# Hybrid attention block: gate vector summed during groups 0 to 3, output projection by row blocks

### What is the reference?

```python
shift, scale, gate = jnp.split(jax.nn.silu(c) @ w_ada[layer] + b_ada[layer], 3, axis=-1)
h = _layernorm(x) * (1.0 + scale[:, None]) + shift[:, None]
proj = h @ w_in[layer]                      # 1024 -> 4104 columns
ya = _diff_attention(...)                   # 4 heads of two maps, width 512
yb = _forgetting_attention(...)             # 8 heads, width 512
y = jnp.concatenate([ya * jax.nn.silu(ag), yb * jax.nn.silu(bg)], axis=-1) @ w_out[layer]
x = _layernorm_affine(DEEPNORM_ALPHA * x + gate[:, None] * y, ln_g[layer], ln_b[layer])
```

### What was edited?

The gate vector is now summed in sixteen steps of one row slab's half (128 x 512, 256 KB): one step at the end of group 0 and five in each of the groups 1, 2 and 3. One buffer takes the loads (`gate_w`, in group slabs 4 and 5 of `y_t`), so each load waits for the step before; the sums stand in slabs 6 and 7. In groups 2 and 4 four matmuls with a column of ones turn each half into columns, the bias is added there, and eight 128 x 128 matmuls against the identity spread it over the partitions at the end. The output projection does all of row block 0 first and then row block 1 by column halves, so that the norm of block 0 stands beside the matmuls of block 1. The rests of w_out's first four slabs are VectorE's, the other four GpSimd's. Own x goes to `k_t`, and it and the last two rows are loaded as soon as the slabs of w_out are under way. Both row blocks' norms end on VectorE alone, with the subtraction of the mean ahead of the reciprocal deviation.

```diff
-        gate_w = [w_raw[:, i].rearrange("p k n -> p (k n)") for i in (2, 1)]
-        gate_sum, gate_b = late_w_hi[:, 1, :], k_t[:, 0:DM]
-        x_own_sb = [wo_raw(rt) for rt in range(2)]
-        gain_b, bias_b = wo_raw(2), wo_raw(3)
+        gate_w = y_t[:, GROUPS - 4:GROUPS - 2, :].rearrange("p g q -> p (g q)")
+        gate_sum = y_t[:, GROUPS - 2:GROUPS, :].rearrange("p g q -> p (g q)")
+        gate_b = late_w_hi[:, 1, :]
+        x_own_sb = [halves(k_t[:, rt * DM:(rt + 1) * DM]) for rt in range(2)]
+        gain_b, bias_b = (halves(w_raw[:, i].rearrange("p k n -> p (k n)")) for i in (2, 1))
...
         def wo_lo_on_dve(n):
-            return n % HALF < 2
+            return n < HALF
...
+            def load_gate(n):
+                half, k = divmod(n, KT)
+                if n:
+                    sp.wait_ge(gate_acc, n)
+                else:
+                    sp.wait_ge(xt_done, 2 * KT)
+                sp.dma_start(gate_w, w_gate[k, :, half * CH:(half + 1) * CH]).then_inc(gate_w_in, 16)
+            for b in range(2, 7):
                 load_block(b)
-            def load_gate(k):
-                if k < 2:
-                    sp.wait_ge(proj_done, job("QG"[k], GROUPS - 1) + 1)
-                else:
-                    sp.wait_ge(gate_acc, k - 1)
-                sp.dma_start(gate_w[k % 2], w_gate[k]).then_inc(gate_w_in[k % 2], 16)
+            load_gate(0)
+            load_block(7)
+            load_block(8)
+            for g in range(1, 4):
+                n = 5 * (g - 1) + 1
+                load_gate(n)
+                load_gate(n + 1)
+                load_block(4 * g + 5)
+                load_gate(n + 2)
+                load_block(4 * g + 6)
+                load_gate(n + 3)
+                load_block(4 * g + 7)
+                load_gate(n + 4)
+                load_block(4 * g + 8)
+            for b in range(21, 4 * GROUPS):
+                load_block(b)
             def load_wo(n):
                 sp.dma_start(wo_raw(n), halves(w_out[n * P:(n + 1) * P, :])).then_inc(wo_in[n], 16)
-            load_gate(0)
             sp.wait_ge(proj_done, job("G", GROUPS - 1) + 1)
             for n in range(HALF):
                 load_wo(n)
-            load_gate(1)
-            sp.wait_ge(s_done, NTT * GROUPS)
-            sp.dma_start(gate_b, b_gate.partition_broadcast(P)).then_inc(rows_in, 16)
             sp.wait_ge(proj_done, job("V", GROUPS - 1, 1) + 1)
             for n in range(HALF, GROUPS):
                 load_wo(n)
-            for k in range(2, KT):
-                load_gate(k)
-            for n in range(HALF):
-                sp.wait_ge(*wo_split(n))
+            sp.wait_ge(s_done, NTT * GROUPS)
+            for rt in range(2):
+                sp.dma_start(x_own_sb[rt], halves(x_own[rt * P:(rt + 1) * P, :])).then_inc(rows_in, 16)
             for dst, row in ((gain_b, ln_g), (bias_b, ln_b)):
                 sp.dma_start(dst, halves(row.partition_broadcast(P))).then_inc(rows_in, 16)
             for rt in range(2):
-                sp.dma_start(x_own_sb[rt], halves(x_own[rt * P:(rt + 1) * P, :])).then_inc(rows_in, 16)
-            for hf in range(2):
-                for rt in range(2):
+                for hf in range(2):
                     sp.wait_ge(z_done[rt], hf + 1)
                     cols = slice(hf * CH, (hf + 1) * CH)
                     sp.dma_start(out[rt * P:(rt + 1) * P, cols], z_out[rt][:, hf, :]).then_inc(stored, 16)
...
-            pool.wait_ge(rows_in, 80)
-            for hf in range(2):
-                part = z_out[0][:, hf, :]
-                pool.wait_ge(z_unit, hf + 1)
-                pool.tensor_tensor(part, part, gain_b[:, hf, :], ALU.mult).then_inc(gain_done, 1)
-                pool.wait_ge(gain_done, hf + 1)
-                pool.tensor_tensor(part, part, bias_b[:, hf, :], ALU.add).then_inc(z_done[0], 1)
...
+            for hf in range(2):
+                u = use("GA", 0, hf)
+                act.wait_ge(misc_done, u + 1)
+                act.activation(gate_b[:, hf * CH:(hf + 1) * CH], misc[u % 2][:, :], ACT.Copy).then_inc(gate_row, 1)
             for rt in range(2):
                 act.wait_ge(end_var, rt + 1)
                 act.activation(newton[:, 0:1], mean_var[:, rt, 1:2], ACT.Ln, bias=eps[:, 0:1]).then_inc(end_ln, 1)
                 act.wait_ge(end_ln, rt + 1)
                 act.activation(rstd[:, rt:rt + 1], newton[:, 0:1], ACT.Exp, scale=-0.5).then_inc(end_rstd, 1)
-                if rt == 0:
-                    act.wait_ge(end_norm, 1)
-                    for hf in range(2):
-                        act.activation(z_out[0][:, hf, :], z_out[0][:, hf, :], ACT.Identity, scale=rstd[:, 0:1], bias=mean_rstd[:, 0:1]).then_inc(z_unit, 1)
...
             def split_wo_lo(n):
                 dve.wait_ge(wo_hi_done, n + 1)
-                dve.wait_ge(proj_done, len(JOBS))
+                dve.wait_ge(proj_done, job("V", GROUPS - 1, 2) + 1)
                 dve.tensor_tensor(wo_lo(n), wo_raw(n), wo_hi(n).bitcast(F32), ALU.subtract).then_inc(wo_ready_d, 1)
-            def add_gate(k):
-                dve.wait_ge(gate_w_in[k % 2], 16 * (k // 2 + 1))
+            def add_gate(n):
+                half, k = divmod(n, KT)
+                dve.wait_ge(gate_w_in, 16 * (n + 1))
+                if n:
+                    dve.wait_ge(gate_acc, n)
                 if k:
-                    dve.wait_ge(gate_acc, k)
-                    ins = dve.scalar_tensor_tensor(gate_sum, gate_w[k % 2], silu_c[:, k:k + 1], gate_sum, ALU.mult, ALU.add)
+                    ins = dve.scalar_tensor_tensor(gate_sum, gate_w, silu_c[:, k:k + 1], gate_sum, ALU.mult, ALU.add)
                 else:
-                    dve.wait_ge(proj_done, job("G", GROUPS - 1) + 1)
-                    ins = dve.tensor_scalar(gate_sum, gate_w[k % 2], silu_c[:, k:k + 1], None, ALU.mult)
+                    ins = dve.tensor_scalar(gate_sum, gate_w, silu_c[:, k:k + 1], None, ALU.mult)
                 ins.then_inc(gate_acc, 1)
+            def take_gate_columns(half):
+                u = use("GC", half)
+                at = slice(half * TPC, (half + 1) * TPC)
+                dve.wait_ge(misc_done, u + 1)
+                dve.tensor_tensor(gate_col[:, at], misc[u % 2][:, 0:TPC], gate_bias[:, at], ALU.add).then_inc(gate_cols, 1)
             for g in range(GROUPS - 1):
+                step = 5 * (g - 1) + 1 if 1 <= g <= 3 else None
                 mask_and_max(g)
                 take_v(g, 0)
                 take_max(g)
                 if 1 <= g <= A_HEADS:
                     take_squares(g - 1)
+                if step:
+                    add_gate(step)
                 subtract_max(g, range(6))
                 take_v(g, 1)
                 subtract_max(g, range(6, 11))
                 take_v(g, 2)
                 subtract_max(g, range(11, NTT))
+                if step:
+                    add_gate(step + 1)
                 split_w_lo(block_of("K", g + 1))
                 take_v(g, 3)
                 if g == 0:
@@ -1186,9 +1202,19 @@
                 elif g <= A_HEADS:
                     normalize_head(g - 1)
                 silu_gate(g)
+                if g in (2, 4):
+                    take_gate_columns((g - 2) // 2)
+                if step:
+                    add_gate(step + 2)
+                    add_gate(step + 3)
                 finish_group(g)
                 if g == 0:
+                    split_w_lo(block_of("V", g + 1))
                     decay_columns()
+                    add_gate(0)
+                    continue
+                if step:
+                    add_gate(step + 4)
                 split_w_lo(block_of("V", g + 1))
@@ -1196,35 +1222,25 @@
             mask_and_max(g)
             take_v(g, 0)
             take_max(g)
-            add_gate(0)
             subtract_max(g, range(6))
             take_v(g, 1)
             subtract_max(g, range(6, 11))
             take_v(g, 2)
             subtract_max(g, range(11, NTT))
+            split_wo_lo(0)
             silu_gate(g)
             take_v(g, 3)
-            split_wo_lo(0)
-            add_gate(1)
             split_wo_lo(1)
             split_y_lo(0)
             split_y_lo(1)
-            add_gate(2)
+            split_wo_lo(2)
             split_y_lo(2)
-            finish_group(g)
-            add_gate(3)
-            split_wo_lo(HALF)
-            split_wo_lo(HALF + 1)
+            split_wo_lo(3)
             for n in range(3, GROUPS - 1):
                 split_y_lo(n)
-                add_gate(n + 1)
+            finish_group(g)
             split_y_lo(GROUPS - 1)
-            dve.wait_ge(rows_in, 80)
-            for hf in range(2):
-                u = use("GA", 0, hf)
-                dve.wait_ge(misc_done, u + 1)
-                half = gate_b[:, hf * CH:(hf + 1) * CH]
-                dve.tensor_tensor(half, half, misc[u % 2][:, :], ALU.add).then_inc(gate_row, 1)
+            dve.wait_ge(rows_in, 64)
             dve.wait_ge(gate_row, 2)
...
```

(103 more changed lines are left out.)

### Where does the old version spend its time?

How to read it: one execution, slowest core, us unless ns; L and a number is a source line. 1 busy time by engine, 2 the same in 40 slices (tenths; PEclk the granted TensorE clock), 3 DMA queues, 4 the chain that set the end, 5 groups by cost and what they waited for, 6 DMA issues and landing times.

```text
span 707.6 us, 8705 instructions; the slowest of 8 cores (704.8 to 707.6 us)
## 1 busy us (share of the span) xinstructions
PE 642.0 (91%) x3052; PEld 500.7 (71%) x3052; DVE 393.6 (56%) x838; ACT 253.3 (36%) x579; POOL 191.0 (27%) x207
## 2 busy tenths in 40 slices
PE   1677999999899999999999999999999999999690
PEld 0245777878587878787878787878787878787460
DVE  4688865653558065806580658065606550659847
ACT  1436754330334133413341445144414441448001
POOL 0124671250108010801080107010801080107602
PEclk9877999999999999999999999999999999999985
DMA  7996001010101010101010101020102020256261
GB/s 241 337 322 187 1 1 61 0 61 1 60 1 60 0 60 1 60 1 59 1 61 1 60 1 60 0 60 1 60 1 59 1 61 1 60 164 194 60 178 59
DMA packets 19771, 47.02 MB, mean 66 GB/s; under 512 B 1808, under 2 KB 6160, under 8 KB 19728
## 3 DMA queue, kind: packets, MB, share of 16 engines
q1 hardware_dynamic: 19728, 46.47, 21.2%
HBM read 45.42 MB, written 1.05 MB: 66 GB/s over the span
## 4 chain that ended last, share of the span: by engine, by line
PE 81%; DVE 8%; issue 3%; ACT 3%; DMA 2%; POOL 2%; SPq 1%; POOLq 0%; DVEq 0%; ACTq 0%
PE proj L1347 18%; PE proj L1348 18%; PE proj L1349 18%; PE st L1415 9%; PE po L1449 7%; DMA w_ada_sb<-in_w_ada 2%; PE misc L1438 2%; POOL acc_den L589 2%; DVE k_t L931 1%; PE po L1431 1%; PE misc L1455 1%; PE st L1277 1%; DVE h_hi L889 1%; DVE stats L857 1%; SPq L476 1%
## 5 line engine op out<-in xcount | busy, mean ns | idle before, releaser
L1347 PE MATMUL proj<-h_hi,w_hi 128*128 128x512 f32 (+1 forms) x608 | 283.6, 466 | 2.8 <-DVE w_lo L902 2.8
L1348 PE MATMUL proj<-h_lo,w_hi 128*128 128x512 f32 (+1 forms) x608 | 225.5, 371 | 0.0
L1349 PE MATMUL proj<-h_hi,w_lo 128*128 128x512 f32 (+1 forms) x608 | 225.3, 371 | 0.0
L1347 PEld LDWEIGHTS proj<-h_hi,w_hi 128*128 128x128 f32 x608 | 115.0, 189 | 31.9 <-issue 13.7
L1348 PEld LDWEIGHTS proj<-h_lo,w_hi 128*128 128x128 f32 x608 | 115.4, 190 | 28.1 <-issue 13.7
L1349 PEld LDWEIGHTS proj<-h_hi,w_lo 128*128 128x128 f32 x608 | 114.6, 189 | 20.7
L551 POOL TENSOR_TENSOR w_lo<-w_raw,w_hi 128x512 fp32r<-128x512 f32 x32 | 40.3, 1282 | 201.4 <-ACT w_hi L635 201.4
L589 POOL TENSOR_TENSOR acc_den<-scores,acc_den 128x448 f32<-128x448 f32 (+6 forms) x112 | 86.6, 773 | 16.9 <-ACT scores L706 0.7
L1415 PE MATMUL st<-q_pad,k_t 128*128 128x512 f32 (+15 forms) x256 | 82.3, 403 | 6.5 <-ACT q_pad L668 6.5
L659 ACT ACTIVATE k_t<-proj 128x512 f32<-128x512 f32 x32 | 19.1, 597 | 175.3 <-PE proj L1349 171.9
L1449 PE MATMUL po<-scores,v 128*128 128x512 f32 (+15 forms) x256 | 78.4, 397 | 0.0
(11 more groups left out here) (203 smaller groups left out, 781.7 us busy)
## 6 DMA issues: line engine op xcount, KB each, us to landing
w_raw<-in_w_blocks SPq DMA_DIRECT2D x32, 512.0 KB, 3.6
w_ada_sb<-in_w_ada SPq DMA_DIRECT2D x16, 512.0 KB, 17.2
early_hi<-in_x SPq DMA_DIRECT2D x8, 512.0 KB, 13.2
w_raw<-in_w_gate SPq DMA_DIRECT2D x8, 512.0 KB, 3.7
late_lo<-in_x SPq DMA_DIRECT2D x4, 512.0 KB, 11.9
late_lo<-in_w_out SPq DMA_DIRECT2D x4, 512.0 KB, 7.5
late_hi<-in_w_out SPq DMA_DIRECT2D x4, 512.0 KB, 11.1
y_t<-in_x SPq DMA_DIRECT2D x2, 512.0 KB, 18.6
```

What stands on the lines that cost most here:

```text
L1347: pe.matmul(out_ap, w_hi[:, b % 2, k, :], hi, start=(k == 0), stop=False)
L1348: pe.matmul(out_ap, w_hi[:, b % 2, k, :], lo, start=False, stop=False)
L1349: ins = pe.matmul(out_ap, w_lo[:, b % 3, k, :], hi, start=False, stop=(k == KT - 1))
```

### What were the times without the change?

| | before |
|---|---|
| median of three runs | 709.12 us (708.79 to 710.2) |
| profiled execution | 709.36 us |
| span of the profiled core (slowest; all: 704.8 to 707.6) | 707.6 us |
| granted TensorE clock, mean of the core | 0.968 |
| TensorE matmul busy | 642.0 us, 91% |
| VectorE busy | 393.6 us, 56% |
| ScalarE busy | 253.3 us, 36% |
| GpSimd busy | 191.0 us, 27% |
| loads of a 512 KB block to `w_raw`, median from issue to landing | 3.6 us |
| end of the last VectorE instruction in the span (start 704.34, 0.75 long) | 705.1 us |
| chain that ended last, by engine | TensorE 81%, VectorE 8%, ScalarE 3%, issue 3% |

### Faster or slower?

New time over old: 0.9922, so faster.

The kernel after the change takes 704.37 us (median of ten runs, 702.79 to 707.15) against 709.95 us for the kernel before (median of eight runs, 708.79 to 710.63): a ratio of 0.9922, 95% interval 0.9907 to 0.9937. Two more runs of the kernel before, at 779.55 and 793.44 us, fell into a slower state of the chip and are not compared. The change makes the kernel 5.6 us faster; 13.1 us were forecast, and the time lies above the range.

A forecast was written before the change was run, and what follows sets the result against it. TensorE was taken to bound the groups and VectorE, by its order and its waits, the end. The sum was 709.1 - 19.1 (end) + 6 (waits in the groups) = 696 us, with 690.5 to 700.5 us in 8 of 10 cases.

The forecast's parts named there:

- Faster, and by the end of the kernel: End of the kernel: ends at 688.5 instead of 707.6 us, 19.1 us shorter; chance of a faster kernel 0.96.
- A wait for the fifth gate load in groups 1 to 3: Ends of groups 1 to 3: late load delays the V weights' low part; V starts 2 us later, three times, 6 us.
- The end: Output projection: w_out's last slab split at 666.4 us, six matmuls of 0.24 us follow, first residual near 668 instead of 688.

### Why the prediction failed in size

**Faster, and by the end of the kernel: right.** The prediction took 19.1 us off the end, because the gate steps, the wait for own x and the order of the output projection no longer stood before the first residual. From the sum of the last but one group (the matmuls that spread its denominator sums) to the end, the profile lost 17.2 us (107.7 to 90.6).

**A wait for the fifth gate load in groups 1 to 3: the mechanism was right, its price was the step that failed.** The prediction said that this load lands late, that VectorE's in-order queue then starts the low part of the next V weights late, and that TensorE loses 2 us three times, 6 us. The waits measured 6.2 us on the slowest core. But the three groups became 13.7 us longer, in the main because each wait is followed by a stretch at half clock (a granted clock of 0.50, 1.2 GHz), which the prediction left out. On that core, in steps of 2 us behind the end of group 1 (columns: stretch, length, TensorE busy with instructions, granted clock, DMA share, GB/s):

```profile
256.00:258.00 2.00, 0.59 (x2) 0.90 0.37 131
258.00:260.00 2.00, 2.00 (x6) 0.50 0.03 8
260.00:262.00 2.00, 2.00 (x7) 0.75 0.00 0
262.00:264.00 2.00, 2.00 (x9) 1.00 0.00 0
```

Half of 2 us, a quarter of 2 us and a tenth of 2 us are 1.7 us lost; the same sum behind the ends of groups 2 and 3 is 1.7 us each. So 6.2 us of waiting and 5.1 us of lost clock make 11.3 of the 13.7 us. With the low part of the V weights (the split) put ahead of the fifth gate step, and nothing else changed, the waits and the half-clock stretches were gone, the three groups were 2.2 us longer than before the change instead of 13.7, and the kernel took 693.4 us, a ratio of 0.9746 instead of 0.9922. With only the three late loads left out it took 692.1 us. **The fifth gate load, on which the V weights waited, is the main cause of the shortfall: it cost 12.5 us of a gain that would have been about 18, and 6 us had been priced for it.**

That the waits came out near the 6 us is in part luck. The terms that the prediction named for one wait, a landing 4.4 us behind the issue of the G block (the load ahead of the gate load), 0.7 us for the step and 0.65 us for half of the split, let V start 1.4 us late and not 2. At the ends of groups 2 and 3 the load landed sooner, 3.9 and 4.0 us behind that issue, but the whole split took 3.4 us beside GpSimd's split, where it took 1.3 us when it was put first.

**Two column matmul groups, left out of the sum.** The gate's column sums each stand on TensorE's chain with 0.79 us, and with the split put first the two periods that hold them are 0.9 and 1.2 us longer than 71.0 us on the slowest core, and 0.9 us each on the other seven. With these 2.2 us, 13.5 of the 13.7 us are accounted for.

**The end: 1.9 us less than forecast.** The prediction let the first residual follow GpSimd's last low part of w_out by six matmuls. GpSimd was done 67.1 us behind the last but one group's sum, within 0.6 us of the time before, but the first residual came 70.5 us behind it and not 68.1. The prediction left out that VectorE's low parts of y run beside GpSimd: four of them took 5.99 us, and 1.61 us with GpSimd's splits left out, and the last group's chain stands behind them in VectorE's queue. Without GpSimd's splits the first residual came 2.5 us sooner against the last but one group's sum, on each of the eight cores. The Trainium skill, page "SBUF — State Buffer", section "SBUF: two separate sides", says that VectorE instructions with two inputs in SBUF and GpSimd instructions that read SBUF exclude each other on a shared pair of ports; the 5.99 us against 1.61 us agree with it.

**The end of group 0: a gain that the prediction missed.** The change takes the V weights' low part ahead of the decay columns there (seventeen small VectorE operations, 3.3 us). Before, TensorE waited 2.8 us for it and then ran at half clock (columns as above):

```profile
186.00:188.00 2.00, 2.00 (x6) 0.50 0.00 0
```

After, it does not wait, and the period from group 0's sum to group 1's is 4.05 us shorter. With this one order put back, the wait was there again (2.63 us) and the kernel took 3.9 us more. It is the same mechanism as the loss in groups 1 to 3, with the other sign, and the row of the wait stood in the page before.

In sum, the span was forecast to fall by 13.1 us and fell by 6.1: +7.7 us in groups 1 to 3, +1.9 at the end, -4.1 at the end of group 0, and +1.4 ahead of it, in which the two profiled cores differ. The mean over the eight cores differs there by 0.3 us; whether the change has a part in it was not tried.

### What carries over to other kernels?

On an engine that runs in order, put the work that another engine waits for ahead of a step that waits for a late load: here one swap of two lines was worth 12.5 us, more than twice what the change as a whole brought. Price a wait of TensorE with what comes behind it: read the granted clock in the stretch after a similar wait of the kernel before. And a single-buffered load that is queued in program order behind a load with a late release is as late as that one, however small it is: here its buffer had been free for 18 us.

### What did the runs show of the hardware that was not expected?

The same wait is followed by half clock in one place and not in another. On core 1 after the change, TensorE waited 1.58 us for the same split at the ends of groups 2 and 3 (timeline):

```profile
328.96 0.59 PE L1376 MATMUL proj<-h_hi,w_hi 128*128 128x512 f32 x1 [1.58 <-DVE w_lo L906]
...
403.47 0.50 PE L1376 MATMUL proj<-h_hi,w_hi 128*128 128x512 f32 x1 [1.58 <-DVE w_lo L906]
```

The granted clock behind the two (columns: stretch, length, TensorE busy with instructions, granted clock, DMA share, GB/s):

```profile
329.00:331.00 2.00, 2.00 (x4) 0.56 0.43 131
331.00:333.00 2.00, 2.00 (x6) 0.59 0.00 0
333.00:335.00 2.00, 2.00 (x9) 1.00 0.00 0
403.00:405.00 2.00, 1.53 (x6) 1.00 0.11 45
405.00:407.00 2.00, 2.00 (x9) 1.00 0.00 0
```

The period with the first is 316.10 to 390.62 = 74.52 us, and 3.5 us over the 70.99 of before; the one with the second is 390.62 to 464.42 = 73.80, and holds 0.9 us of the column sums too, so that its wait cost 1.9 us. The Trainium skill, page "TensorE: Matmul & The Clock Gate", section "Part 1: The HAM clock gate", says that the clock is set to full or to half by how busy the array has been of late, and that this is watched in a rhythm that doesn't start with the kernel. Full and half clock agree with these rows; the rhythm itself is shown by no run here. The waits also bear on the spread: with them, the cores of one execution lay 8.2 us apart (693.3 to 701.5), and with the split put first 2.2 us (688.0 to 690.2). The three groups took 220.2 to 226.7 us by core, where they had taken 213.0 us on every core before the change. As the slowest core is timed, such waits cost more than they do on the median core.
